# Ordering the work of a fused attention and convolution block by a calendar of booked durations

## What was changed

No instruction's arithmetic is changed except that four row blocks are multiplied by the layer norm's gain on VectorE instead of GpSimd. What changes is the plan. `book` gives every piece a duration from a table and places it at the first gap of its engine that is long enough after its inputs, and the end it books is what later pieces and the bank's next use are reckoned from. A unit is put into bank 3 where the plan finds the bank free, whether it fills a wait of the scores or of P times V (then ahead of its even share, and as many as fit) or goes by its share; it is no longer held to one in two steps. The first 9 us of loads are in the plan's clock now. `gcv` is no longer placed behind `uc`; only GpSimd's `gcm` is. In the merge stage, the closing pieces of a row block are booked after the next merge unit's pieces.

```diff
+HOP = 0.15
+US = dict(setup=3.0, eyes=0.6, eyes2=1.4, lhsg=0.4, gfar=0.2, grow=0.6, bt8=1.2, late=6.5, neglam=0.2, lam=0.2,
+          v_act=0.6, v_dve=0.7, q=0.7, k=0.6, t_ga=0.6, t_b=0.6, t_gc=0.6, t_y=0.85, sga=0.7, u=0.7, gcv=0.7, gcm=1.2,
+          y=0.75, ybf=0.75, ysq=0.65, mean_sb=0.6, msq=0.7, var_sb=0.7, lnv=1.95, rstd=1.95, cen=1.2, scl=1.6, aff=0.8, uc=0.9,
+          rs=0.2, rl=0.25, o1=0.8, o2p=1.35, od=0.85, osq=1.15, ssq=0.7, ms=0.25, rp=1.15, f1=0.85, f2=1.05, oaT=0.7,
+          m1=0.7, m2=0.75, mt=1.4, resid=1.3, sqr=1.25, st1=0.25, st2=0.25, rp2=0.6, sh=0.2, nrm=1.25, gain_dve=1.25, gain_pool=2.4,
+          gain2=2.2, add_dve=1.7, add_pool=2.4, neg=0.2, cent=1.0, ends=1.2, scaled=0.75, added=1.3,
+          load=0.6, small=2.0, gscr=5.0, u4=1.0, ln=0.3, ldx=0.1, st=0.1)
...
-    def put(self, engine, when, *item):
-        self.items[engine].append((when, len(self.items[engine]), item))
-        self.when[item] = when
+    def book(self, engine, ready, us, *item):
+        held = self.items[engine]
+        k = len(held)
+        while k and held[k - 1][0] > ready:
+            k -= 1
+        if k and held[k - 1][1] > ready:
+            ready = held[k - 1][1]
+        while k < len(held) and held[k][0] < ready + us:
+            ready = held[k][1]
+            k += 1
+        held.insert(k, (ready, ready + us, item))
+        self.when[item] = ready + us
+        return ready + us + HOP
+
+    def put(self, engine, ready, *item):
+
+        return self.book(engine, ready, US[item[0]], *item)
...
-        start = max([self.now] + [self.bank_time[b] for b in banks] + [self.when[x] + 0.3 for x in behind])
+        start = max([self.now] + [self.bank_time[b] for b in banks] + [self.when[x] + HOP for x in behind])
...
+        self.items["pe"].append((start, start + us, item))
+        self.when[item] = self.now = start + us
+        return self.now + HOP
+
+    def empty(self, engine, ready, item, banks):
+
+        end = self.put(engine, ready, *item)
         for b in banks:
-            self.bank_time[b] = when + 0.4
+            self.bank_time[b] = end
...
-            order[e] = [item for _, _, item in sorted(self.items[e])]
+            order[e] = [item for _, _, item in self.items[e]]
...
-            w = self.take_th(end + 0.2, "t_gc", "gc", a, b)
-            self.put("act", w, "t_gc", "gc", a, b)
-            w = max(w + 1.0, self.when["uc", a, b] + 0.8)
-            self.empty("dve", w, ("gcv", a, b), [bank])
-            self.put("pool", w + 1.0, "gcm", a, b)
-            self.give_th(("gc", a, b), w + 2.5, "gcm", a, b)
+            w = self.put("act", self.take_th(end, "t_gc", "gc", a, b), "t_gc", "gc", a, b)
+            w = self.empty("dve", w, ("gcv", a, b), [bank])
+            w = self.put("pool", max(w, self.when["uc", a, b] + HOP), "gcm", a, b)
+            self.give_th(("gc", a, b), w, "gcm", a, b)
...
-        w = max(end + 0.5, self.when["msq", t] + 0.8)
-        self.empty("dve", w, ("var_sb", t), [FB])
-        self.put("act", w + 1.0, "lnv", t)
-        self.put("act", w + 1.6, "rstd", t)
+        w = self.empty("dve", max(end, self.when["msq", t] + HOP), ("var_sb", t), [FB])
+        w = self.put("act", w, "lnv", t)
+        w = self.put("act", w, "rstd", t)
         for cc in range(4):
-            self.put("dve", w + 1.0 + 1.5 * cc, "cen", t, cc)
-            self.put("pool", w + 3.0 + 1.5 * cc, "scl", t, cc)
-            wt = self.take_th(w + 4.7 + 1.5 * cc, "t_y", "y", t, cc)
-            self.put("act", wt, "t_y", "y", t, cc)
-            self.put("dve", wt + 1.0, "aff", t, cc)
-            self.put("dve", wt + 2.0, "uc", t, cc)
-            self.give_th(("y", t, cc), wt + 2.8, "uc", t, cc)
+            c = self.put("dve", self.when["mean_sb", t] + HOP, "cen", t, cc)
+            c = self.put("pool", max(c, w), "scl", t, cc)
+            c = self.put("act", self.take_th(c, "t_y", "y", t, cc), "t_y", "y", t, cc)
+            c = self.put("dve", c, "aff", t, cc)
+            c = self.put("dve", c, "uc", t, cc)
+            self.give_th(("y", t, cc), c, "uc", t, cc)
...
+        if i >= 4:
+            end = max(end, self.when["pv", i - 4] + HOP)
+        end = self.book("act", end, 0.2 + 0.00167 * ncol, "exp", i)
+        for b in sb:
+            self.bank_time[b] = end
+            self.bank_by[b] = ("exp", i)
...
-        w = end + 2.0
-        for engine, lag, kind in (("dve", 0.0, "rs"), ("dve", 0.3, "rl"), ("dve", 0.6, "o1"), ("pool", 0.6, "o2p"), ("dve", 2.4, "od"),
-                                  ("pool", 3.2, "osq"), ("dve", 5.0, "ssq"), ("dve", 5.6, "ms"), ("pool", 5.9, "rp"), ("dve", 7.2, "f1"),
-                                  ("dve", 8.0, "f2")):
-            self.put(engine, w + lag, kind, h, t)
-        self.trs.append((h, t, w + 9.0))
+            e = self.book("act", w, 0.5 if bi < 2 else 0.42, "osb", h, t, bi)
+            self.bank_time[ACC[bi]] = e
+            self.bank_by[ACC[bi]] = ("osb", h, t, bi)
+        w = self.put("dve", e, "rs", h, t)
+        o = self.put("dve", w, "o1", h, t)
+        w = self.put("dve", w, "rl", h, t)
+        w = self.put("pool", w, "o2p", h, t)
+        d = self.put("dve", max(o, w), "od", h, t)
+        w = self.put("pool", d, "osq", h, t)
+        w = self.put("dve", w, "ssq", h, t)
+        w = self.put("dve", w, "ms", h, t)
+        w = self.put("pool", w, "rp", h, t)
+        w = self.put("dve", w, "f1", h, t)
+        self.put("dve", w, "f2", h, t)
+        self.trs.append((h, t))
...
+        if self.trs and self.when["f2", *self.trs[0]] + HOP <= self.now:
+            self.transpose()
             return True
         return False
+
+    def transpose(self):
+        h, t = self.trs.pop(0)
+        end = self.pe(0.4, ("tr", h, t), [FB], behind=[("f2", h, t)])
+        end = self.empty("dve", max(end, self.when["sga", h, t] + HOP), ("oaT", h, t), [FB])
+        s = self.sga[h, t]
+        self.sga_time[s] = end
+        self.sga_by[s] = ("oaT", h, t)
...
+    needs = {"conv": lambda t, cc: [("u4", t, cc)], "mean": lambda t: [("ybf", t, cc) for cc in range(4)],
+             "var": lambda t: [("ysq", t, cc) for cc in range(4)]}
+
+    def ready(what, *key):
+
+        return max([P.bank_time[FB]] + [P.when[x] + HOP for x in needs.get(what, lambda *k: ())(*key)])
+
     cost = [0.35 + 0.65 * min(4, 4 * t + 4 - j) / 4 for h, t, j in STEPS]
     per_head = len(STEPS) // 4
-    last = -2
+    done, n_units = 0.0, 0
+
+    def fill(h, late):
+
+        if P.bank_time[FB] > P.now + 0.2:
+            return False
+        if P.transposes():
+            return True
+        left = groups[h]
+        if left and (late or (n_units - len(left) + 0.5) * total < done * n_units) and ready(*left[0]) <= P.now + 0.2:
+            unit(*left.pop(0))
+            return True
+        return False
+
     for i in range(len(STEPS) + LOOK):
-        left = []
+        h = STEPS[min(i, len(STEPS) - 1)][0]
         if i < len(STEPS):
-            h = STEPS[i][0]
             if i % per_head == 0:
                 for g in range(h):
                     while groups[g]:
                         unit(*groups[g].pop(0))
                 total, n_units, done = sum(cost[i:i + per_head]), len(groups[h]), 0.0
             done += cost[i]
+            while max(P.bank_time[4 + (i % 2) * 2:6 + (i % 2) * 2]) > P.now + 0.4 and fill(h, True):
+                pass
             P.scores(i)
-            left = groups[h]
-        first = i >= LOOK and STEPS[i - LOOK][2] == 0
-        nxt = i + 1 >= LOOK and i + 1 - LOOK < len(STEPS) and STEPS[i + 1 - LOOK][2] == 0
-        if i - last >= 2:
-            if P.transposes():
-                last = i - 1
-            elif left and (first or not nxt and (n_units - len(left) + 0.5) * total < done * n_units):
-                unit(*left.pop(0))
-                last = i
+        fill(h, False)
         if i >= LOOK:
+            while max([P.when["exp", i - LOOK] + HOP] + (P.bank_time[:3] if STEPS[i - LOOK][2] == 0 else [])) > P.now + 0.4 and fill(h, True):
+                pass
             P.pv(i - LOOK)
...
-            side = "pool" if NTB - 8 <= k < NTB - 4 else "dve"
+            closing.append((k, w))
+
+    def close():
+
+        while closing:
+            k, w = closing.pop(0)
             side2 = "pool" if NTB - 8 <= k else "dve"
-            P.put("act", end + 1.7, "sqr", k)
-            P.put("dve", end + 2.0, "st1", k)
-            P.put("dve", end + 3.0, "st2", k)
-            P.put("pool", end + 3.3, "rp2", k)
-            P.put("dve", end + 4.2, "sh", k)
-            P.put("act", end + 4.6, "nrm", k)
-            if k < NTB - 4:
-                P.put(side, end + 6.2, "gain_" + side, k)
-            else:
-                P.put("dve", end + 6.2, "gain2", k)
-            P.put(side2, end + 8.0, "add_" + side2, k)
-            P.put("sp", end + 10.5, "st", k, 0)
-
-    outs = []
+            a = P.put("dve", w, "st1", k)
+            w = P.put("act", w, "sqr", k)
```

(111 more changed lines are left out.)

48 lines of the change are left out of this document (21 added, 27 removed).

## The computation

```python
proj = h @ w_in                                      # (B, S, 5632)
q, k, v, g_attn, glu, g_conv, gates = split(proj)
# branch A: 4 heads, causal, two softmaxes per head, T5 bias
p = softmax(q1 k1^T * s + bias) - lam * softmax(q2 k2^T * s + bias)
o = rms_norm(p @ v, subln_w) * (1 - lambda_init) * silu(g_attn)
y_attn = o @ w_attn_proj
# branch B
a, bgate = split(glu);  u = a * sigmoid(bgate)
u = causal_depthwise_conv(u, conv_w, width=31) + conv_b
u = silu(layer_norm(u, conv_ln_g, conv_ln_b)) * silu(g_conv)
y_conv = u @ w_conv_proj + b_conv_proj
# merge
merged = sigmoid(gates_a) * y_attn + sigmoid(gates_c) * y_conv
out = layer_norm(ALPHA * h + merged @ w_out, post_ln_g, post_ln_b)
```

## Where the time went without the edit

| | |
|---|---|
| median of 3 runs | 699.16 us (696.96 to 717.71) |
| profiled execution, its own time | 697.18 us |
| its span, slowest core | 695.6 us (cores 691.1 to 695.6) |
| TensorE matmuls busy | 618.6 us (89%) |
| VectorE busy | 308.4 us (44%) |
| ScalarE busy | 309.3 us (44%) |
| GpSimd busy | 219.2 us (32%) |

### Its profile

One profiled execution on the slowest core, in us unless ns is written; L12 is line 12 of the kernel. 1 busy time (PEld: TensorE's weight loads), 2 busy tenths in 40 slices (PEclk: granted clock), 3 DMA queues, 4 the chain that ended last, 5 costly groups with the idle time before them and its releaser, 6 DMA issues.

```text
span 695.6 us, 12463 instructions; the slowest of 8 cores (691.1 to 695.6 us)
## 1 busy us (share of the span) xinstructions
PE 618.6 (89%) x4282; PEld 319.7 (46%) x4282; DVE 308.4 (44%) x524; ACT 309.3 (44%) x462; POOL 219.2 (32%) x214
## 2 busy tenths in 40 slices
PE   4899999998889996999799794869999999999993
PEld 1344444554445453555445452324444444466771
DVE  1113151115671538324762739512336536635465
ACT  0121212665775767666766665212223413424342
POOL 8000000013430415122521626562222222226752
PEclk9999999999989999999989997989999999999998
DMA  8993440113011120111011241299203203302421
GB/s 111 169 157 71 95 87 1 47 49 81 1 31 45 52 48 9 52 45 29 1 34 33 49 75 62 33 172 212 38 28 124 92 1 123 121 1 92 151 79 75
DMA packets 28322, 48.27 MB, mean 69 GB/s; under 512 B 6079, under 2 KB 19812, under 8 KB 27876
## 3 DMA queue, kind: packets, MB, share of 16 engines
q0 software_dynamic: 9152, 19.93, 18.3%
q1 hardware_dynamic: 19108, 27.54, 12.4%
HBM read 50.13 MB, written 8.39 MB: 84 GB/s over the span
## 4 chain that ended last, share of the span: by engine, by line
PE 62%; DVE 10%; issue 9%; POOL 7%; DMA 6%; ACT 5%; DVEq 1%; POOLq 0%; ACTq 0%; SPq 0%
PE pd L756 39%; PE pd L909 7%; PE pd L862 6%; DMA xT<-xt 4%; PE pd L836 4%; PE pd L811 3%; PE pd L843 2%; ACT pT L975 2%; ACT osb L984 2%; DMA ohs<-onehot 1%; POOL osb L1395 1%; DVE oab L1226 1%; DVE od L1219 1%; DVE ycf L1173 1%; POOL xT L1320 1%
## 5 line engine op out<-in xcount | busy, mean ns | idle before, releaser
L975 ACT ACTIVATE pT<-pd 128x1024 bf16<-128x1024 f32 (+3 forms) x160 | 141.0, 895 | 70.9 <-PE pd L836 37.4
L756 PE MATMUL pd<-xT,wg 128*128 128x512 bf16 (+1 forms) x640 | 119.2, 340 | 0.2 <-DMA wg<-w_gate 0.2
L862 PE MATMUL pd<-vaug,pT 128*128 128x130 bf16 x1088 | 91.9, 222 | 2.5 <-ACT osb L984 2.1
L756 PEld LDWEIGHTS pd<-xT,wg 128*128 128x128 bf16 x640 | 63.0, 99 | 51.2 <-issue 3.6
L756 PE MATMUL pd<-xT,wh 128*128 128x512 bf16 x336 | 79.1, 379 | 7.9 <-DVE ycf L1150 6.2
L862 PEld LDWEIGHTS pd<-vaug,pT 128*128 128x128 bf16 x1088 | 70.2, 98 | 33.9 <-issue 19.8
L1024 ACT ACTIVATE sg<-pd 128x512 f32<-128x512 f32 (+1 forms) x80 | 38.9, 507 | 98.8 <-PE pd L756 87.3
L1412 POOL TENSOR_TENSOR mergedT<-sg,sg 128x512 bf16<-128x512 f32 (+1 forms) x40 | 45.8, 1146 | 89.7 <-DVE sg L1244 89.7
L836 PE MATMUL pd<-qT,kT 64*128 64x512 bf16 (+3 forms) x320 | 58.4, 361 | 3.9 <-ACT pT L975 3.3
L948 ACT ACTIVATE th<-pd 128x512 f32<-128x512 f32 x48 | 28.8, 601 | 71.9 <-PE pd L756 70.3
L909 PE MATMUL pd<-wout,mergedT 128*128 128x512 bf16 x256 | 56.8, 379 | 1.5 <-POOL mergedT L1412 1.2
(11 more groups left out here) (121 smaller groups left out, 769.9 us busy)
## 6 DMA issues: line engine op xcount, KB each, us to landing
xres<-x SPq DMA_DIRECT2D x16, 512.0 KB, 4.0
y<-hres SPq DMA_DIRECT2D x14, 512.0 KB, 2.7
u<-upad SPq DMA_DIRECT2D x192, 33.8 KB, 1.9
wg<-w_gate POOLq DMA_DIRECT2D x8, 512.0 KB, 11.9
wh<-w_head POOLq DMA_DIRECT2D x3, 768.0 KB, 8.4
u<-upad SPq DMA_DIRECT2D x64, 33.7 KB, 1.9
xT<-xt POOLq DMA_DIRECT2D x8, 256.0 KB, 16.4
wab<-w_ab POOLq DMA_DIRECT2D x4, 512.0 KB, 14.9
```

Of the source, the lines that this page charges most:

```text
L756: ins = e.matmul(out, left(c), right(c), start=(c == 0), stop=(c == n - 1))
L862: ins = e.matmul(ps[own][:, col:col + 130], pT[i % 4][:, c, (rr - r) * 128:(rr - r + 1) * 128], vaug[:, j, h, :], start=(j == 0 and first) ...
L975: e.activation(out=pT[i % 4][:, :, 0:ncol], in_=src[:, :, 0:ncol], func=AF.Exp, scale=SCALE).then_inc(signals["exp"], 1)
```

## Timing with the edit

Run time went up by 1.6%.

The changed kernel takes 708.74 us (median of 4 runs, 708.47 to 709.47) against 698.06 us for the kernel before in the same session. The ratio of the times is 1.0162 with a 95% interval of 1.0135 to 1.0188: about 11 us slower, where 20 us less was forecast. The ratio leaves out one execution of the kernel before, 717.71 us, which fell in the chip's slower state; without it that kernel's median is 696.96 us. The profiled execution has a span of 707.9 us on its slowest core (699.7 to 707.9 us).

The account below looks back on a forecast made before the run. TensorE was taken to bound the kernel, held up at head ends by the other engines' list order. 19 us of waits, 2 to 3 us of clock and at most 1 us in the merge made about 20: 699 - 20 = 679 us, range 666 to 696.

Parts of the forecast that it names:

- it puts units only where the bank is free, so scores and P times V go on meanwhile: At the four head ends: units go only where bank 3 is free, while attention matmuls continue; no separate size given.
- The 19 us of bank waits: At the four head ends: 8 of 11.0 us for gate pieces, 7 of 9.1 for q's copy, 4 of 6.2 for convolution's copy.
- The gate pieces' 8 us: Waits for the gate pieces of L1058 at the head ends: 8 of 11.0 us expected back.
- The clock: At the head ends, granted clock falls to 0.69 to 0.91 after idling; shorter idles should give back some 2 to 3 us.
- The merge stage: Merge stage: TensorE is full there, so reordering gives at most 1 us.
- The 5.3 us behind `gcm`: Wait at L1386, taken as a chain through the last layer norm: stays or grows by 2 us.
- The rival that was named: Head ends: strict lists delay copies and exponentials, 3 us more lost per stretch, about 711 us; slower by over 2%: chance 0.06.

## Looking back

### Why the prediction was wrong, point by point

The forecast was 679 us (666 to 696): 19 us less waiting for bank 3 and for the gate pieces, 2 to 3 us of clock, and little else. Measured were 708.74 us against 698.06 us.

**The main cause.** The rule that places a unit only where bank 3 is booked as free, or becomes free soon, often finds no place, and what it puts off piles up. In the plan that the changed kernel makes, the bank is booked as full at 27 of the 42 places of the last head where the rule looks. Seven units (four conv gates, an attention gate, and the last tile's mean and variance) run after the last P times V; there was one before. They went one after another through bank 3 with nothing to overlap. The stretch from the last P times V to the first merge matmul grew from 31.7 to 57.8 us, 26.1 us. With one line that puts the leftover gates into four banks in turn, the kernel took 691.5 us instead of 708.7, 0.9917 of the kernel before (0.9894 to 0.9941). That one run takes back 17.2 us, more than the whole loss of about 11 us. The same line in the kernel before wasn't run; it has one such leftover, with a wait of 2.3 us behind it.

**What the 26.1 us are.** Six more units than before are in that stretch. At full clock four gates take 1.73 us each (418.27 to 420.00 in the run with four banks) and the mean and variance 0.86 us each (417.41 to 418.27), 8.6 us in all. That much was merely moved, and the attention steps should have become 8.6 us shorter for it. The other 17.5 us are new: 7.6 us more of waits for bank 3 (9.9 us against 2.3), 3.6 us more for the first merge weights, and 6.1 us because TensorE ran more of its work at 1.2 GHz (busy time 34.11 - 19.34 = 14.8 us more, for 8.6 us of moved work). The longest wait of the stretch, 9.9 us, is as long in both kernels. The run with four banks takes 16.4 us out of the stretch: 9.3 us of waits, 7.8 of them for bank 3, and 7.1 us of slow clock (mean clock 0.76 against 0.88). It also brings the variance 11.8 us forward, and with it the layer norm that the 9.9 us wait for; its plan moves four transposes behind the variance too, so the banks alone were not tried.

**The step "it puts units only where the bank is free, so scores and P times V go on meanwhile".** The first half is right: scores and P times V did go on. The step failed because nobody asked when the postponed units would run instead. The attention steps took 297.1 us against 303.4 us, but with 8.6 us less work in them, so at equal work they are 2.3 us longer, not 19 us shorter. The same happens inside them: at the ends of the second and the third head three units each are left over (one each before) and go through bank 3 back to back. TensorE's timeline at the end of the second head:

```profile
255.82 1.02 PE L834 MATMUL pd<-ysq,onesdiv 128*128 128x512 bf16 x4 [1.46 <-DVE sga L1136]
257.86 1.89 PE L834 MATMUL pd<-xT,wh 128*128 128x512 bf16 x8 [1.01 <-DVE var_sb L1239]
260.87 1.89 PE L834 MATMUL pd<-xT,wh 128*128 128x512 bf16 x8 [1.12 <-DVE qT L1206]
```

That is 3.6 us of waits, and as much again at the end of the third head. No run spread these over other banks.

**The 19 us of bank waits.** They were counted as if no other wait would take their place. In the attention steps q's copy went from 9.1 to 5.3 us and the convolution's from 6.2 to 0.6 us: 9.4 us back of the 11 us expected for these two. All waits for VectorE in these steps fell from 26.0 to 11.0 us. But TensorE's idle time in them was 33.6 us (303.39 - 269.76) before and 34.1 us (297.12 - 263.05) after. The waits for exponentials and for the accumulators' copies, both of ScalarE, rose from 5.8 to 22.0 us. ScalarE's timeline at the end of the first head shows why:

```profile
181.02 1.28 ACT L1026 ACT_TABLE_LOAD   x1
182.32 0.81 ACT L1026 ACTIVATE th<-ycf,hb,hg 128x512 f32<-128x512 f32 x1
183.03 0.46 ACT L1062 COPY osb<-pd 128x390 f32<-128x390 f32 x1
...
186.51 0.81 ACT L1026 ACTIVATE th<-ycf,hb,hg 128x512 f32<-128x512 f32 x1 [0.95 <-POOL ycf L1458]
187.23 2.88 ACT L1053 ACTIVATE pT<-pd 128x1024 bf16<-128x1024 f32 x3
```

TensorE's at the same place:

```profile
188.37 0.61 PE L914 MATMUL pd<-qT,kT 64*128 64x512 bf16 x2 [6.38 <-ACT pT L1053]
```

Four tanh pieces of the layer norm (at 182.32, 183.40, 184.48 and 186.51 us), with three copies out of the accumulators between them, stand ahead of the exponentials. The tanh pieces are booked at the pace at which GpSimd feeds them. By the change's table that is one every 1.6 us (`scl`), each 0.85 us long (`t_y`), so 0.75 us are free between two. A copy booked at 0.5 us fits in; an exponential of a full step, booked at 0.2 + 0.00167 x 512 = 1.06 us, doesn't. So the exponentials stand behind the fourth tanh, and TensorE waits 6.38 us. ScalarE even stands idle for 0.95 us before the fourth tanh with exponentials ready, and the load of another function table (1.28 us) falls into the same wait. A calendar that takes the first gap that is long enough gives the gaps to the short pieces and makes the long ones wait, whoever needs them more. The Trainium skill, PSUM — Partial Sum Buffer, section Engine vs sequencer instructions, says that the queues of ScalarE, VectorE and GpSimd are strictly first in, first out. The trace agrees: the exponential of the scores issued at 180.73 us ran only at 187.23 us, after the fourth tanh.

With exponentials put ahead of those tanh pieces the kernel took 699.4 us. Their waits fell from 17.1 to 4.7 us, but the copies' rose from 4.9 to 18.1 us, and the attention steps were only 2.1 us shorter at equal work. Putting the copies first as well wasn't tried, so how much of these 22 us is order and how much is ScalarE's load stays open.

**The gate pieces' 8 us.** Of 11.0 us, 8 us were expected back, mainly because the multiply that empties a conv gate's bank (`gcv`) no longer has to stand behind the layer norm's last piece for that channel block (`uc`). Nothing came (11.6 us). The longest wait, 9.9 us in both kernels, was not mainly a matter of the place of `gcv`: the tanh of that gate needs one of four buffers, and the last layer norm holds all four until its first `uc` is done. ScalarE's and VectorE's timelines of the changed kernel:

```profile
445.29 0.60 ACT L1026 ACTIVATE th<-pd 128x512 f32<-128x512 f32 x1 [1.25 <-DVE upad L1257]
```

```profile
444.50 0.69 DVE L1257 SCALAR_TENSOR_TENSOR upad<-th,ycf 128x512 bf16<-128x512 f32 x1 [0.17 <-DVE ycf L1251]
...
449.08 0.68 DVE L1136 SCALAR_TENSOR_TENSOR th<-th,pd 128x512 f32<-128x512 f32 x1
```

The gate's matmuls are done at 440.0 us. The first `uc` ends at 445.2 us and lets the tanh start at 445.29; `gcv` then stands another 3.2 us behind the other three channels' pieces and runs at 449.08; TensorE goes on at 449.90. The calendar knows of the buffers but adds none.

**The clock.** 2 to 3 us were to come back. Instead the mean granted clock over the attention steps went from 0.97 to 0.95, and TensorE's busy time in them fell by 6.7 us (269.76 - 263.05) for 8.6 us less work: 1.9 us were lost. The longest single wait in these steps is 6.4 us now and was 4.6 us; behind it a pair of score matmuls takes 0.61 us, where it takes 0.39 us at full clock.

**What was right.** The merge stage was full and stayed full (TensorE busy for 93% of it before and 94% after), and besides the wait behind `gcm`, GpSimd's closing multiply of a gate, its waits fell by 1.0 us (1.5 to 0.5 us), where 1 us at most was forecast.

**The 5.3 us behind `gcm`.** They were said to stay or grow, as a chain through the last layer norm; they went, because they were a matter of order. GpSimd's timeline of the kernel before has the last two `gcm` pieces behind 13 load issues:

```profile
454.02 2.72 POOL L1355 DMA_DIRECT2D wg<-w_gate  x5 [1.09 <-PE pd L756]
456.68 4.28 POOL L1359 DMA_DIRECT2D wout<-w_out  x8
460.86 2.39 POOL L1386 TENSOR_TENSOR upad<-upad,th 128x512 bf16<-128x512 bf16 x2
```

The calendar puts them ahead (the last one at 469.24 us, these issues from 470.33 us), and from the first merge matmul to the end the kernel takes 236.6 instead of 242.0 us. This gain stands in every run with the calendar's lists (235.2 to 236.9 us) and in neither with the old ones (242.3 us). It has a price: the first three merge weights are issued behind six `gcm` pieces, at 463.43 us, and TensorE waits 3.8 us for them just before the stretch. That wait, too, is in every run with the calendar's lists (3.1 to 3.8 us) and at most 0.2 us in the others, so some 2 us of the 5.4 stay.

**The rival that was named.** The time on the other side was given as about 711 us, near the measured 709, by exponentials and bank copies held behind booked work. That the number is near is luck in the main. The exponentials part exists (17.1 us of waits), but in the attention steps it cancels against the bank waits. It acts another way: with exponentials first, the plan finds more places for units and leaves four over instead of seven, and 9.3 us come back. Once the leftover gates have four banks, the same edit brings only 0.6 us more (690.9 against 691.5 us), so the exponentials cost time mainly by way of the leftovers. The lists of the calendar are no loss with this sequence: with the same sequence for TensorE and the old lists the kernel took 722.1 us. They are a loss with the old sequence (705.6 us against 697.7), where the waits for q's copy and the convolution's rose from 15.3 to 23.0 us. Lists and sequence have to be judged together.

### What to carry to other kernels

Filler work that may be put off needs a bound on how far: count what is left when the work that hides it ends, at every such end and not only the last, and ask what each leftover costs alone. When a rule removes waits, look for the engine that will be next in turn, here ScalarE, before the waits are counted as gained. And when the phase changes, free the fixed assignments: one line that lets leftovers use the banks that the finished phase no longer needs was worth 17 us here, and turned a kernel that is 11 us slower than the one before into one that is 6 us faster.

### What the runs showed that was not expected

- A drain in which every unit waits for its predecessor costs twice: 9.3 us of waits brought 7.1 us of half clock (8 matmuls of 128x512 took 3.57 us at 421.64 us into the span, 1.89 us at full clock) with them.
- The two halves of the change are far from additive: lists alone +7.9 us (705.64 - 697.69), sequence alone +24.4 us (722.10 - 697.69), both together +10.7 us (708.74 - 698.06).
- Read out of the plans that the two programs make, the first merge matmul is put at 381 us by the old one, where its trace has 453.6, and at 468 us by the calendar, where its trace has 471.3. The first gave the better time. The calendar forecast the start of the merge to within 4 us, and with it the pile of leftovers in front of it; nothing in its rule looks at that pile.
